# Gate projections wholly from high and low parts, a later recurrence scan, and attention outputs copied by ScalarE

### What is the reference?

```python
z = x @ w_in            # columns: rnn stream | q | k | v | rnn gate | attn gate
g_rnn, g_attn = sigmoid(z[..., GR_OFF:GA_OFF]), sigmoid(z[..., GA_OFF:])   # 1024 columns each
# branch A: convolution u, then the linear recurrence
a = exp(log_a); b = sqrt(-expm1(2 * log_a)) * gx * u          # gx, log_a: sigmoids of u @ w
h = associative_scan(a, b)                                    # h_t = a_t * h_(t-1) + b_t
# branch B: 16 heads over a chunk-banded window, sink added to the softmax
p = softmax(concat([s, sink]))[..., :-1];  o = p @ v
merged = g_rnn * (h @ w_br_rnn) + g_attn * (o @ w_br_attn)
x = layernorm(alpha * x + merged @ w_out)
... # experts, second layernorm
```

### What does the change do?

1. All sixteen gate chunks go by `over_parts`. `SPLIT`, the list of pieces with parts, gains `D_G` to `D_G + 3`; their high and low parts are made in four new places on each of ScalarE and VectorE: two in the loop over the queries (c = 5 and 7), two around the first pair's `mask_and_max`.
2. The recurrence becomes a function, called after `mask_and_max(1)` in the loop's first turn.
3. `keep_output` moves from VectorE to ScalarE, ahead of the copies of the next pair's transposes.

```diff
-SPLIT = list(range(D_IN + 1, D_KV)) + list(range(D_Q, D_G)) + list(range(D_G + 4, D_ROUTER))
+SPLIT = list(range(D_IN + 1, D_KV)) + list(range(D_Q, D_ROUTER))
+F_Q = SPLIT.index(D_Q)
 F_G = SPLIT.index(D_G + 4)
...
 # TensorE, gate_chunks
-                        if m >= KC:
+                        if D_G + m // 2 in SPLIT:
                             over_parts(...)
...
 # ScalarE, loop over the queries
-                    if c in (1, 3):
-                        high_parts(L, 5 + c // 2)
+                    if c % 2:
+                        high_parts(L, F_Q + 2 + c // 2)
...
                 last.then_inc(s_pT_kept, 1)
+                high_parts(L, F_G - 2)
                 keep_gates(GATES_AHEAD[1])
                 act.wait_ge(m2_ready, (L + 1) * (KC // 2))
                 activation(glF, glF, ACT.Sqrt).then_inc(mult_ready, 1)
+                high_parts(L, F_G - 1)
                 keep_gates(GATES_AHEAD[2])
...
+                def keep_output(c):
+                    act.wait_ge(s_o, L * (KC + 1) + c + 2)
+                    activation(qT[:, c, 0:TP], ps[:, 6, 0:TP], ACT.Copy).then_inc(o_ready, 1)
...
                     if c > 0:
                         keep_gates(GATES_WITH[c])
+                    if c > 0:
+                        keep_output(c - 1)
                     act.wait_ge(s_pT, n + 1)
...
+                keep_output(KC - 1)
                 act.wait_ge(o_ready, (L + 1) * (KC + 1))
...
 # VectorE, loop over the queries
-                    if c in (1, 3):
-                        low_parts(L, 5 + c // 2)
+                    if c > 0 and c % 2:
+                        low_parts(L, F_Q + 2 + c // 2)
...
+                low_parts(L, F_G - 2)
                 mask_and_max(0)
-                dve.wait_ge(mult_ready, L + 1)
-                ... (the recurrence, now the body of recurrence())
-                def keep_output(c):
-                    dve.wait_ge(s_o, L * (KC + 1) + c + 2)
-                    V.tensor_copy(qT[:, c, 0:TP], ps[:, 6, 0:TP]).then_inc(o_ready, 1)
+                low_parts(L, F_G - 1)
+                def recurrence():
+                    ...
...
                     if c == 0:
                         mask_and_max(1)
-                    if c > 0:
-                        keep_output(c - 1)
+                        recurrence()
                     if c in LOW_WITH:
                         low_parts(L, F_G + LOW_WITH.index(c))
-                keep_output(KC - 1)
```

More of the change, by code:

```diff
@@ L1549, in mask_and_max @@
                     soften(w, sinkP[:, L, c, :, :].rearrange("p b h -> p (b h)"), n)
+                low_parts(L, F_G - 2)
                 mask_and_max(0)
-                dve.wait_ge(mult_ready, L + 1)
[L1555 to L1564, removed]
-                def keep_output(c):
-                    dve.wait_ge(s_o, L * (KC + 1) + c + 2)
-                    V.tensor_copy(qT[:, c, 0:TP], ps[:, 6, 0:TP]).then_inc(o_ready, 1)
+                low_parts(L, F_G - 1)
+                def recurrence():
+                    dve.wait_ge(mult_ready, L + 1)
+                    link(V.memset(gl_[:, :, 0:1], 1.0))
+                    V.memset(a_[:, :, 0:1], 0.0)
+                    V.memset(a_[:, :, US - 1:US], 0.0)
+                    link(V.tensor_tensor(gxF, gxF, glF, ALU.mult))
+                    h0 = prm[:, V_H0 * KC:V_H0 * KC + KC].rearrange("p (c o) -> p c o", o=1)
+                    link(V.tensor_copy(gx_[:, :, US - 1:US], h0))
+                    V.tensor_tensor_scan(glF, aF, gxF, 0.0, ALU.mult, ALU.add).then_inc(h_scan, 1)
+                    dve.wait_ge(h_scan, L + 1)
+                    V.tensor_copy(st[:, 0, :], gl_[:, :, TP - 1])
+                    V.tensor_copy(st[:, 1, :], gl_[:, :, U - 1]).then_inc(st_ready, 1)
                 dve.wait_ge(s_o, L * (KC + 1) + 1)
```

### What did one profiled run look like?

The page is one execution under the profiler, slowest core; times in us unless marked ns, Lnnn a source line. Parts: engine busy times, 40 slices in busy tenths (PEclk is TensorE's granted clock), DMA queues, the critical chain, the costliest instruction groups (busy, mean ns, idle before and its releaser), DMA issues.

```text
span 1592.7 us, 25352 instructions
## 1 busy us (share of the span) xinstructions
PE 1555.7 (98%) x9472; PEld 1038.0 (65%) x9472; DVE 736.5 (46%) x1509; ACT 569.0 (36%) x1102; POOL 24.9 (2%) x40
## 2 busy tenths in 40 slices
PE   7999999999999999999999999999999999999996
PEld 7968997655654565465598689975465556546554
DVE  5668666332433333233474786562243333324335
ACT  4756434222232232223257564342223223222322
POOL 2000000000000000000010000000000000000000
PEclk9999999999999999999999999999999999999998
DMA  8553446599999999999536434457999999999991
GB/s 235 187 197 97 134 159 244 212 372 403 407 402 406 406 408 391 406 416 406 190 120 219 157 105 139 151 220 309 403 409 399 406 407 405 400 407 408 398 405 44
DMA packets 141557, 477.38 MB, mean 300 GB/s; under 512 B 10020, under 2 KB 74084, under 8 KB 108724
## 3 DMA queue, kind: packets, MB, share of 16 engines
q1 hardware_dynamic: 139728, 473.50, 76.7%
q0 software_dynamic: 1408, 2.85, 0.6%
q10 hardware_dynamic: 356, 0.13, 0.0%
HBM read 474.88 MB, written 1.57 MB: 299 GB/s over the span
## 4 chain that ended last, share of the span: by engine, by line
PE 93%; DVE 4%; ACT 1%; issue 1%; DMA 0%; SPq 0%; DVEq 0%
PE ps L902 28%; PE ps L925 14%; PE ps L565 6%; PE ps L578 6%; PE ps L579 6%; PE ps L580 6%; PE ps L946 4%; PE ps L947 4%; PE ps L885 4%; PE ps L884 4%; PE ps L887 2%; PE ps L934 1%; PE ps L863 1%; PE ps L912 1%; PE ps L687 1%
## 5 line engine op out<-in xcount | busy, mean ns | idle before, releaser
L902 PE MATMUL ps<-experts,xg 128*64 128x512 f32 x2048 | 445.0, 592 | 0.0
L902 PEld LDWEIGHTS ps<-experts,xg 128*64 128x64 f32 x2048 | 146.9, 137 | 291.5 <-issue 290.6
L925 PE MATMUL ps<-experts,hid 128*64 128x512 f32 x1024 | 226.8, 595 | 0.4 <-ACT hid L1267 0.4
L578 PE MATMUL ps<-parts 128*128 128x288 f32 x736 | 223.3, 303 | 0.7 <-DVE dense_lo L1393 0.4
L580 PE MATMUL ps<-parts,dense_lo 128*128 128x288 f32 x736 | 216.7, 294 | 0.0
L1731 DVE SCALAR_TENSOR_TENSOR yl<-ps,gsl,yh 128x512 fp32r<-128x512 f32 x128 | 96.0, 750 | 255.0 <-ACT yh L1275 255.0
L1719 DVE TENSOR_TENSOR hid<-ps,hid 128x256 f32<-128x256 f32 x64 | 27.2, 425 | 378.6 <-ACT hid L1262 378.6
L1262 ACT ACTIVATE hid<-ps 128x256 f32<-128x256 f32 x64 | 24.6, 384 | 404.8 <-PE ps L902 404.8
L925 PEld LDWEIGHTS ps<-experts,hid 128*64 128x64 f32 x1024 | 71.6, 137 | 131.9 <-issue 128.0
L1254 ACT ACTIVATE xg<-ps,gperm_all 128x256 f32<-128x256 f32 x256 | 130.8, 562 | 71.8 <-PE ps L887 71.8
L578 PEld LDWEIGHTS ps<-parts 128*128 128x128 f32 x736 | 138.3, 188 | 4.2 <-issue 2.6
(11 more groups left out here) (286 smaller groups left out, 1997.4 us busy)
## 6 DMA issues: line engine op xcount, KB each, us to landing
experts<-in_w SPq DMA_DIRECT2D x384, 1024.0 KB, 9.6
dense<-in_w_in SPq DMA_DIRECT2D x34, 1024.0 KB, 5.5
dense<-in_w_br_rnn SPq DMA_DIRECT2D x8, 1024.0 KB, 5.2
dense<-in_w_br_attn SPq DMA_DIRECT2D x8, 1024.0 KB, 5.2
dense<-in_w_out SPq DMA_DIRECT2D x8, 1024.0 KB, 5.4
dense<-in_ws SPq DMA_DIRECT2D x6, 1024.0 KB, 5.7
tok<-in_x_prompt SPq DMA_DIRECT2D x1, 1024.0 KB, 5.3
out_y_prompt<-tok SPq DMA_DIRECT2D x2, 512.0 KB, 2.6
```

Source lines behind the costliest of these rows:

```text
L578: mm(bank[:, 0:T], w_hi[:, k, col:col + P], hi[:, k, :], start=k == 0, stop=False)
L902: last = mm(ps[e % 2 * CAP:(e % 2 + 1) * CAP, UP[u], :], xg[:, k, e * CAP:e * CAP + CAP], experts[:, e, 0:2, k * DE:k * DE + DE], start=k ...
L925: last = mm(ps[e % 2 * CAP:(e % 2 + 1) * CAP, DOWN[u][b], :], hidT[:, u, m, e % 2 * CAP:(e % 2 + 1) * CAP], experts[:, e, 2, m * D + b * 5 ...
```

### What were the times without the change?

| | |
|---|---|
| time, median of 3 runs | 1596.23 us (1594.54 to 1596.55) |
| the profiled execution's own time | 1594.48 us |
| its span | 1592.7 us |
| TensorE busy | 1555.7 us (98%) |
| VectorE busy | 736.5 us (46%) |
| ScalarE busy | 569.0 us (36%) |
| granted TensorE clock, mean | 0.997 |
| chain that ended last, by engine | PE 93%, DVE 4%, ACT 1%, issue 1% |

### Faster or slower?

Run time went up by 0.68%.

The changed kernel took 1607.02 us (median of 4 runs, 1605.52 to 1608.04) against 1595.74 us for the kernel before beside it: a ratio of 1.0068, 95% interval 1.0056 to 1.0079. It is 11.3 us slower.

What follows compares the result with a forecast made beforehand. TensorE was taken to bound the stage, with short waits for VectorE and ScalarE. Transposes 2.7 us later, less about 1 us won back, give net 1.7 us per layer, 3.4 in both: 1599.6 us, range 1591 to 1604.

Steps and rivals of the forecast that it cites:

- A chunk saves 0.77 us, and the second pair's scores come 4.5 us earlier: Per layer, seven gate chunks up to the second pair's scores save 5.4 us, of which 0.9 goes to softmax waits.
- From these scores to the transposes VectorE needs 2.5 + 7.9 + 4.0 = 14.4 us: Second pair's scores to its transposes: 2.5 us mask, 7.9 us recurrence, 4.0 us third pair's mask plus second pair's scaling.
- So the transposes start 2.7 us later: Second pair's transposes: start at 131.3 instead of 128.58, after some 7 us with little TensorE work.
- VectorE then wins back 1 us: Behind the second pair's transposes: with no outputs to copy, VectorE recovers about 1 us before TensorE is the bound again.
- ScalarE has room for the copies of the outputs: Output copies moved off VectorE: ScalarE was expected to have room for them; no separate time was given.

### Why was the prediction wrong?

The prediction had the right sign and the right cause, and a third of the size. It forecast 1.7 us later in each layer, 3.4 us in all, 1599.6 us; measured were 5.5 us a layer and 11.3 us in all, and 1607.02 us lay above the range.

**The main cause is the place of the recurrence.** Put back ahead of the loop over the pairs, with everything else of the change kept, the kernel took 1595.54 us, ratio 1.0001 (0.9991 to 1.0011) to the kernel before; moved alone, in the kernel before, it cost 18.7 us. VectorE works its list in order, so the third pair's mask, whose scores were there at 122.7, began at 131.54, behind the scan, and the scaling of the second pair, for which TensorE's transposes waited, behind that: TensorE stood 8.2 us in each layer. The Trainium skill says the same in "TensorE: Matmul & The Clock Gate", section "Architectural detail: the array is 16× 32×32, not 1× 128×128": VectorE's queue is strictly first in, first out; the trace agrees, with this mask's 8.8 us.

Step by step:

- *A chunk saves 0.77 us, and the second pair's scores come 4.5 us earlier.* They came 3.2 us earlier (67.9 to 64.7 us, both counted from a fixed product early in the layer). One us of the missing 1.3 is the clock, which fell to 0.57 behind a wait of 1.9 us ahead of them: with constants on TensorE in that wait they came 4.2 us earlier, and so they did with the recurrence put back, where the clock happened to stay at 1.00.
- *From these scores to the transposes VectorE needs 2.5 + 7.9 + 4.0 = 14.4 us.* Right to 0.4: 135.58 - 120.77 = 14.8 us. TensorE, with one chunk and one output to do, stood 8.2 us; the prediction spoke of some 7 us with little work, and gave no price for what that does to the clock.
- *So the transposes start 2.7 us later.* 4.5 us (76.0 to 80.5), by the two differences above.
- *VectorE then wins back 1 us.* **This is the step that failed.** The third pair's transposes were not 1 us nearer but 1.0 us farther off, 5.5 us late (82.8 to 88.3), and the stage stayed 5.5 us late to its end, in both layers: 11.0 of the 11.3 us. What the sum lacked, here and in the step of the second pair's scores, was TensorE's clock, put at nothing without a reason: after the 8.2 us the granted clock was 0.50, the next transposes took 1.54 us in place of 0.88, and it came back some 4 us on. With the two waits filled with constants the third pair's transposes were 2.9 us late, which is a gain of 0.6 on the 3.5 of the second pair's: a win-back was there, and the slow clock ate it. In all the clock is 127.3 - 124.7 = 2.6 of the 3.8 us a layer that the forecast was short: 1.0 ahead of the second pair's scores and 1.6 behind the long wait. The other 1.2 us are smaller misses: 0.3 in the scores, 0.4 in VectorE's work from them to the transposes, 0.4 in the win-back, the rest rounding.
- *ScalarE has room for the copies of the outputs.* It had: TensorE's listed waits for ScalarE went from 3.1 to 2.6 us a layer with the change. On ScalarE in place of VectorE the copies are worth 3.8 us by the medians (1599.34 to 1595.54 us, both with the scan early; 2.5 us by the means).

In a layer, TensorE's listed waits grew from 5.2 to 13.0 us, by 7.8, and the clock cost 2.6 us; with 5.5 us as the net, 4.9 us are left as what the chunks saved, of the 6.2 us that eight at 0.77 would give. Where the remaining 1.3 us went was not traced. The two layers' 2.6 us make 5.2 us, nearly all of the 5.5 us by which the two profiled executions differ (1607.38 us for the changed kernel, 1601.91 us with constants in its waits). The medians differ by 7.1 us (1607.02 and 1599.89 us), because the profiled execution with constants was 2.0 us above its kernel's median.

The chunks' gain in time showed only where the scan was late: gate chunks from parts and moved copies together brought 1614.54 to 1607.02 us. With the scan early the same two brought nothing (1595.87 to 1595.54 us). By the rows a wait of 4.5 us for VectorE before the first pair's transposes, with the clock at 0.50 behind it, took the gain: the added low parts, 2.35 us a piece, stand in the same list as the recurrence. That they make this wait is read from the rows; no run left them out alone.

### What carries over to other kernels?

Before a long operation is moved in an in-order engine's list, find the next result that another engine waits for behind its new place, and count the work that this engine has until then: here VectorE had 14.8 us of work, 8 of them the recurrence, between a pair's scores and its transposes, and TensorE had some 6.6 us to fill them. Price an idle time of TensorE with the slow clock behind it, not by its length alone: here the clock added 1.6 us to a wait of 8.2. And work saved on one engine by splitting operands on two others was a gain here only where those two did not come last.

### What did the hardware show?

- A wait of 8.2 us took the granted clock from 1.00 to 0.50 (1.2 GHz of 2.4), and it was back at 1.00 near 140 us, about 4 us after the work resumed at 135.58. In "HAM oscillation — how this bites in real kernels" the Trainium skill ("TensorE: Matmul & The Clock Gate") names idle gaps as what brings the fall; the trace agrees, but the dip to 0.57 at 98 to 102 us came behind a wait of only 1.9 us and a few small transposes and scores. Such a dip is not certain: with the recurrence put back the clock stayed at 1.00 behind a wait of 2.0 us in the same place, in both layers, and with the chunks from parts alone it fell in the first layer (0.64) and not in the second. What decides it is not shown; where it came, the second pair's scores were 1.0 us later (64.7 against 63.7 us).
- Products of constants whose result nobody read, 1.88 us of them in the shorter wait of a layer and 7.13 us in the longer, made the changed kernel 7.1 us quicker (1607.02 to 1599.89 us); the clock then stayed at 1.00.
- The scan over 2328 elements a partition took 5.01 us, a plain product of two operands of that shape 2.57 us. The Trainium skill ("DVE: opcode table, instruction layouts, handler registers and perf-mode slots", section "6. Datapath and trigger behaviour") says that the built-in scan runs at half throughput; the ratio here is 1.95.
